# Convolution module: neighbouring channels in neighbouring partitions, its vectors fetched as rows and turned by TensorE

## What was changed

Output channel m * 128 + p of the first product now stands in partition p of chunk m, so each weight block is 128 neighbouring columns. The weights of the second product are fetched in the matching order of rows. The small vectors (two halves of the first bias, 31 rows of taps, depthwise bias, LayerNorm weight and bias) are fetched as 36 rows of 1024 numbers into 36 partitions, in the phase before and ahead of the large weights; TensorE turns them with 8 transposes ahead of the norm's, and ScalarE copies the result out of the accumulator bank between the squares of the norm and its modulation.

```diff
+        CONV_ROWS = 2 + CONV_W + 3
+        CROW_AT = TT * D + KC * (T + 2 * PAD) + KC * T
+        conv_rows = W[0:CONV_ROWS, CROW_AT:CROW_AT + D]
 
         def load_conv_weights(sp, low):
             v = pw1_w[0].rearrange("(p k) n -> p k n", k=KC)
             if low:
+                sp.dma_start(conv_rows[0:2, :], pw1_b[0].rearrange("(s n) -> s n", s=2)).then_inc(cvec_in, 16)
+                sp.dma_start(conv_rows[2:2 + CONV_W, :], dw_w[0]).then_inc(cvec_in, 16)
+                for a, src in enumerate((dw_b, conv_ln_w, conv_ln_b)):
+                    sp.dma_start(conv_rows[2 + CONV_W + a:3 + CONV_W + a, :], src).then_inc(cvec_in, 16)
                 sp.dma_start(pw1_low, v[:, PW1_HIGH:KC]).then_inc(pw1_in, 16)
-                sp.dma_start(PW2, pw2_w[0].rearrange("(p k) n -> p k n", k=KC)).then_inc(pw2_in, 16)
+                sp.dma_start(PW2, pw2_w[0].rearrange("(k p) n -> p k n", k=KC)).then_inc(pw2_in, 16)
...
-            b1 = carve(2 * KC).rearrange("p (s k) -> p s k", s=2)
-            taps = carve(CONV_W * KC).rearrange("p (w k) -> p w k", w=CONV_W)
-            vec = carve(3 * KC).rearrange("p (a k) -> p a k", a=3)
+            columns = carve(CONV_ROWS * KC).rearrange("p (k r) -> p k r", k=KC)
+            b1 = columns[:, :, 0:2].rearrange("p k s -> p s k")
+            taps = columns[:, :, 2:2 + CONV_W].rearrange("p k w -> p w k")
+            vec = columns[:, :, 2 + CONV_W:].rearrange("p k a -> p a k")
...
                 def _(sp):
-                    with nc.allow_non_contiguous_dma("vectors by (p, k), rows for every partition"):
-                        sp.dma_start(b1, pw1_b[0].rearrange("(s p k) -> p s k", s=2, k=KC)).then_inc(cvec_in, 16)
-                        sp.dma_start(taps, dw_w[0].rearrange("w (p k) -> p w k", k=KC)).then_inc(cvec_in, 16)
-                        for a, src in enumerate((dw_b, conv_ln_w, conv_ln_b)):
-                            sp.dma_start(vec[:, a], pk(src[0])).then_inc(cvec_in, 16)
+                    with nc.allow_non_contiguous_dma("rows for every partition"):
...
                 def _(act):
-                    norm_act(act, ns, 1, 0)
-                    act.wait_ge(cvec_in, 80)
+                    square_rows(act, ns)
+                    act.wait_ge(rows_turned, 1)
+                    act.copy(columns, banks[7][:, 0:KC * CONV_ROWS].rearrange("p (k r) -> p k r", k=KC)
+                             ).then_inc(cvec_ready, 1)
+                    modulate_act(act, ns, 1, 0)
+                    act.wait_ge(cvec_ready, 1)
...
-                    dve.wait_ge(cvec_in, 80)
+                    dve.wait_ge(cvec_ready, 1)
...
                 def _(pe):
+                    pe.wait_ge(cvec_in, 80)
+                    for k in range(KC):
+                        last = pe.transpose(banks[7][:, k * CONV_ROWS:(k + 1) * CONV_ROWS],
+                                            conv_rows[:, k * P:(k + 1) * P], ident[0:CONV_ROWS, 0:CONV_ROWS])
+                    last.then_inc(rows_turned, 1)
                     norm_pe(pe, ns)
...
-                                last = pe.matmul(banks[m][:, s * T:(s + 1) * T], PW1(k)[:, s * D + m:(s + 1) * D:KC],
+                                last = pe.matmul(banks[m][:, s * T:(s + 1) * T], PW1(k)[:, s * D + m * P:s * D + (m + 1) * P],
                                                  hT[:, k, :], start=(k == 0), stop=(k == KC - 1))
```

More of the change, by code:

```diff
@@ L1598, in build_encoder @@
         pw1_in, pw2_in = sem("pw1_in"), sem("pw2_in")
+        cvec_in = sem("cvec_in")
+        CONV_ROWS = 2 + CONV_W + 3
+        CROW_AT = TT * D + KC * (T + 2 * PAD) + KC * T
+        conv_rows = W[0:CONV_ROWS, CROW_AT:CROW_AT + D]
         def load_conv_weights(sp, low):
@@ L1610, in conv @@
             ns = norm_sems("conv_norm")
-            names = ("cvec_in gate_in pads_clear pw1_done sig_ready glu_ready tap_done diag_ready diag_used y_act "
+            names = ("rows_turned cvec_ready gate_in pads_clear pw1_done sig_ready glu_ready tap_done diag_ready diag_used y_act "
                      "mean_done cen_ready csq_ready var_done var_ready rs_ready yn_ready act_ready pw2_done own_dve ones_set").split()
-            (cvec_in, gate_in, pads_clear, pw1_done, sig_ready, glu_ready, tap_done, diag_ready, diag_used, y_act,
+            (rows_turned, cvec_ready, gate_in, pads_clear, pw1_done, sig_ready, glu_ready, tap_done, diag_ready, diag_used, y_act,
              mean_done, cen_ready, csq_ready, var_done, var_ready, rs_ready, yn_ready, act_ready, pw2_done, own_dve,
@@ L1619, in conv @@
             Y = carve(KC * T).rearrange("p (m t) -> p m t", m=KC)
+            assert wpos[0] == CROW_AT
             Ysq = carve(KC * T).rearrange("p (m t) -> p m t", m=KC)
             sig = carve(2 * T).rearrange("p (b t) -> p b t", b=2)
-            b1 = carve(2 * KC).rearrange("p (s k) -> p s k", s=2)
-            taps = carve(CONV_W * KC).rearrange("p (w k) -> p w k", w=CONV_W)
-            vec = carve(3 * KC).rearrange("p (a k) -> p a k", a=3)
+            columns = carve(CONV_ROWS * KC).rearrange("p (k r) -> p k r", k=KC)
+            b1 = columns[:, :, 0:2].rearrange("p k s -> p s k")
+            taps = columns[:, :, 2:2 + CONV_W].rearrange("p k w -> p w k")
+            vec = columns[:, :, 2 + CONV_W:].rearrange("p k a -> p a k")
             ones = carve(P)
```

## What the kernel has to compute

```python
def conformer_conv(h, pw1_w, pw1_b, dw_w, dw_b, ln_w, ln_b, pw2_w, pw2_b):
    a = h @ pw1_w + pw1_b                                   # (256, 1024) @ (1024, 2048)
    g = a[..., :D_MODEL] * jax.nn.sigmoid(a[..., D_MODEL:])
    y = lax.conv_general_dilated(g, dw_w[:, None, :], window_strides=(1,),
                                 padding=[(CONV_W // 2, CONV_W // 2)],   # CONV_W = 31
                                 dimension_numbers=('NWC', 'WIO', 'NWC'),
                                 feature_group_count=D_MODEL) + dw_b
    y = jax.nn.silu(layer_norm(y, ln_w, ln_b))
    return y @ pw2_w + pw2_b                                # (256, 1024) @ (1024, 1024)

x = x + g1 * conformer_conv(rms_norm(x, norm1_w) * (1 + sc1) + sh1, ...)
```

## Baseline

| what | value |
|---|---|
| median of three runs | 1505.33 us (1502.72 to 1506.05) |
| profiled execution, its own time | 1504.68 us |
| profiled execution, span of the trace | 1502.7 us |
| TensorE busy | 1413.5 us, 94% of the span |
| VectorE busy | 528.1 us, 35% |
| ScalarE busy | 277.2 us, 18% |
| L1798, matmuls of the first product | 256 records, 61.8 us busy |
| L1798, weight loads | 256 records, 61.5 us busy |
| L1757, taps on VectorE | 173 records, 69.1 us busy |
| DMA packets under 512 bytes | 23736 of 88159 |

### Its profile

The page is one execution under the profiler, slowest core; times in us unless marked ns, Lnnn a source line. Parts: engine busy times, 40 slices in busy tenths (PEclk is TensorE's granted clock), DMA queues, the critical chain, the costliest instruction groups (busy, mean ns, idle before and its releaser), DMA issues. The chain is left out here.

```text
span 1502.7 us, 18758 instructions
## 1 busy us (share of the span) xinstructions
PE 1413.5 (94%) x6860; PEld 745.0 (50%) x6860; DVE 528.1 (35%) x1227; ACT 277.2 (18%) x539; POOL 32.7 (2%) x41
## 2 busy tenths in 40 slices
PE   5997879999999999999969998899999999999996
PEld 1435346544445454545449853644545454545453
DVE  1366424232323232222335962522323222222223
ACT  1025311111111111111112341211111111111111
POOL 3011000000000000000000000000000000000000
PEclk8999989999999999999989999899999999999998
DMA  9966764899999999999780475669999999999990
GB/s 350 355 238 213 311 241 194 336 405 419 418 408 415 409 418 413 410 420 409 325 320 29 155 263 220 266 271 400 416 420 396 422 417 401 422 418 413 409 404 30
DMA packets 88159, 510.93 MB, mean 340 GB/s; under 512 B 23736, under 2 KB 25831, under 8 KB 29359
## 3 DMA queue, kind: packets, MB, share of 16 engines
q1 hardware_dynamic: 84191, 507.81, 84.0%
q10 hardware_dynamic: 3552, 2.24, 0.5%
q0 software_dynamic: 368, 0.25, 0.1%
HBM read 507.20 MB, written 3.06 MB: 340 GB/s over the span
## 5 line engine op out<-in xcount | busy, mean ns | idle before, releaser
L1567 PE MATMUL bank<-ring,W 128*64 128x512 f32 x1056 | 241.1, 598 | 0.0
L1529 PE MATMUL bank<-ring,W 128*64 128x512 f32 x1088 | 239.3, 592 | 0.9 <-DVE W L1316 0.9
L1529 PE MATMUL bank<-ring,hT 128*64 128x512 f32 x1024 | 225.2, 592 | 0.0
L1409 PE MATMUL bank<-pick,split 128*128 128x256 f32 x1120 | 166.7, 292 | 0.0
L1374 DVE SCALAR_TENSOR_TENSOR split<-bank,W,split 128x512 fp32r<-128x512 f32 x132 | 99.1, 751 | 190.1 <-ACT split L1207 185.5
L1348 DVE TENSOR_TENSOR W<-W,bank 128x256 f32<-128x256 f32 x66 | 41.0, 621 | 353.8 <-ACT W L1197 353.8
L1529 PEld LDWEIGHTS bank<-ring,W 128*64 128x64 f32 x1088 | 78.9, 137 | 154.6 <-issue 154.6
L1529 PEld LDWEIGHTS bank<-ring,hT 128*64 128x64 f32 x1024 | 73.6, 137 | 146.2 <-issue 146.2
L1508 PE MATMUL bank<-split,pickT 128*128 128x512 f32 x528 | 140.7, 408 | 3.3 <-DVE split L1374 3.3
L1409 PEld LDWEIGHTS bank<-pick,split 128*128 128x128 f32 x1120 | 142.3, 190 | 1.0 <-issue 1.0
L1207 ACT ACTIVATE split<-bank,W 128x512 fp32r<-128x512 f32 x132 | 90.7, 687 | 244.3 <-PE bank L1567 244.3
(11 more groups left out here) (246 smaller groups left out, 1040.4 us busy)
## 6 DMA issues: line engine op xcount, KB each, us to landing
ring<-in_exp_w_gate SPq DMA_DIRECT2D x132, 1024.0 KB, 9.0
ring<-in_exp_w_up SPq DMA_DIRECT2D x132, 1024.0 KB, 11.4
ring<-in_exp_w_down SPq DMA_DIRECT2D x132, 1024.0 KB, 10.1
ring<-in_ada_w SPq DMA_DIRECT2D x48, 1024.0 KB, 6.8
ring<-in_pw_w SPq DMA_DIRECT2D x4, 2048.0 KB, 10.1
ring<-in_w_in SPq DMA_DIRECT2D x4, 1952.0 KB, 11.9
ring<-in_w_out SPq DMA_DIRECT2D x1, 4096.0 KB, 14.8
ring<-in_pw_w SPq DMA_DIRECT2D x1, 4096.0 KB, 16.5
```

The costliest lines, as they stand in the source:

```text
L1409: last = pe.matmul(bank[:, k * QS:(k + 1) * QS], h[:, t, kk * P:(kk + 1) * P], pick[:, v, t, :], start=(t == 0 and h is H_hi), stop=(t == ...
L1529: last = pe.matmul(banks[4][64 * b:64 * b + 64, :], xgT[v][:, k, c0:c0 + 64], gu(slot(2 * u + b), k), start=(k == 0), stop=(k == KC - 1))
L1567: last = pe.matmul(banks[6 + h][64 * b:64 * b + 64, :], UT[:, j, 64 * b:64 * b + 64], down(slot(2 * u + b), j, h), start=(j == 0), stop=(j ...
```

## Expected

TensorE was taken to bound the kernel where the change acts. A saving of 6.8 less 0.3, about 6.5 us or 0.43%, gave 1498.8 us, 8 in 10 between 1495.0 and 1502.0.

## On the chip

The edit hardly moved the run time (-0.37%).

The changed kernel took 1503.22 us (median of 22 runs), the kernel before 1507.43 us in 22 runs of the same series. The ratio is 0.9963, with a 95% interval of 0.9948 to 0.9978: 5.6 us less, between 3.3 and 7.8 us. The two medians are 4.2 us apart; the ratio leaves out two slow runs of the changed kernel (1557.73 and 2087.70 us, with a granted clock of 0.91 and 0.65 over the whole execution against 0.96 to 0.97 in the others).

The account below looks back on a forecast made before the run.

Parts of the forecast that it names:

- main cause: TensorE's first product: weight loads fall from 337 to 190 ns, the pace from 240 to 213 ns a record.
- The term of 6.8 us: TensorE's first product: 256 records at 27 ns less each take 6.8 us off TensorE's path.
- The way to the end: From the first product onward: the saving reaches the end, as TensorE's chain releases all later work; about 6.5 us.
- 7 us of room: VectorE's taps before the sum over channels: they end at 880.3 us, chunk 5 is needed later, leaving VectorE 7 us.
- The early vectors save nothing: ScalarE's wait of 6.40 us for the vectors before its diagonals: removing it saves nothing by itself.
- 0 to 0.5 us for the transposes of the rows: Eight small transposes and the copy, while TensorE and ScalarE wait for the norm: a cost of 0 to 0.5 us.
- The way to the other side: SyncE's queue, held back by rows and 4 KB pieces: first weights over 10 us late, 1509 us; slower had chance 0.04.

Follow-up runs that it names:

- second trace: The changed kernel run once more with no edit, beside the kernel before: 1503.19 us (12 runs), a ratio of 0.9959 (0.9945 to 0.9974).

## Looking back

### Why the prediction was right

It was right in direction, in size (0.43% forecast; 0.37% measured, 0.22 to 0.52%) and in its main cause, and it missed one cost. The closeness of the two figures is partly luck: the sum with its terms as measured is 4.2 us or 0.28%, also inside the interval. Its absolute figure of 1498.8 us, with a range of 1495.0 to 1502.0, was counted from a median before of 1505.33 us in three runs; with 22 runs that median is 1507.43 us and the one after is 1503.22 us, just above the range as written.

**The main cause: weight blocks of neighbouring columns.** The prediction said that TensorE's first product, 61.3 us without a gap, would pass from 240 to 213 ns a record because its weight loads would fall from 337 to 190 ns. With this edit alone in the kernel before, the loads took 190 ns, the pace was 216 ns, and the product took 55.1 us; with everything of the change but this (the old order of channels, blocks of every eighth column, vectors still fetched early as rows) the whole kernel stood at a ratio of 0.9992 (0.9974 to 1.0009), against 0.9959 (0.9945 to 0.9974) for the full change on the same chip. The gain is 6.2 us in the phase. The term of 6.8 us was 0.6 us too large: 213 ns came from 16 records whose first and last start were read to a tenth of a microsecond, and over 15 intervals that rounding alone is worth several nanoseconds, times 256. In the timeline the same 16 records give 216 ns (3.62 us less the last record's 0.38 us, over 15). The product of 256 and 27 ns is also 6.9 us and not 6.8.

The 32 bytes between neighbours of an old weight block are the reading that fits the longer loads. The Trainium skill, "SBUF — State Buffer", section "Door 1: The DMA port swizzle", says that SBUF is read in lines of 16 bytes and that each access which crosses into a new line pays. By that rule every element of the old blocks pays, and the trace agrees with 337 against 190 ns; other strides were not run here.

**The way to the end.** The prediction said that VectorE's taps had 7 us of room, so that the saving would pass on in full. Up to the LayerNorm's sum, which needs all channels, it did: with neighbouring columns alone the sum began 110.1 us after the release (the moment at which SyncE could issue the first fetch for the phase), instead of 116.8 us. With the whole change VectorE ended its taps at 881.53 us in the second trace of the changed kernel and TensorE began the sum at 883.15 us, so that VectorE had no say there either. But VectorE gains only from three of the eight chunks, and its lead over the sum shrank from 5.4 us to 1.5 or 1.6 us (about 2 us more until its chunk is asked for): much more off TensorE at this place would meet VectorE. Behind the sum single traces do not show the saving in full. To the next phase's first product the kernel with neighbouring columns alone took 172.4 instead of 177.6 us, 5.2 us less of 6.7; behind the sum the trace of before had the clock at half for 3.4 us and that one for 10.2 us.

**The early vectors save nothing.** So the prediction had it, since ScalarE's wait for them lay beside the product. It held: with the old vector fetches and only the columns changed, ScalarE waited 8.26 us for them and the phase was as quick as in any kernel.

**The step that failed: 0 to 0.5 us for the transposes of the rows.** The prediction put them into the time in which TensorE waits for the norm, and did not ask when the rows would land. TensorE's order has them ahead of the tokens' transposes, and the last row landed 10.5 us after the release, past the moment at which the tokens were ready (9.4 us). The product therefore began 16.3 us, in a second trace 16.2 us, after the release instead of 14.2: 2.0 to 2.1 us lost, four times the upper bound of the term. The phase's ledger is 6.2 less 2.0 to 2.1, about 4.2 us, which the second trace shows (the sum at 112.6 instead of 116.8 us) and which lies inside both measured intervals.

**Why the rows were late.** The 31 rows of taps go through one of the 16 DMA engines. Sent with nothing behind them, the 36 rows of vectors took 7.9 us to land, and over 3.6 us in the middle of that their packets kept 6.4% of 16 engines busy, which is one engine all the time, at 26 GB/s; with 6 MB of weights behind them it was 10.5 us. When the taps were sent as 16 and 15 rows with the same weights behind them, they kept 40.6% of the engines busy over 1 us and landed in at most 4.8 us, TensorE waited for no transfer, the product began 13.9 us after the release, and the kernel's ratio was 0.9933 (0.9908 to 0.9959). The Trainium skill, "DMA: Bandwidth & Descriptors", section "Why a DMA increments its semaphore by 16 and not by 1", states that a transfer uses the largest number of engines up to 16 that divides the slowest dimension of both sides. By that rule 31 rows use one engine, 16 use sixteen and 15 use fifteen, and the traces agree: 7.9 us alone as against at most 4.8 us in company.

**The way to the other side** was named as fetches that hold the first weights back by over 10 us, for two reasons: SyncE's queue and the 4 KB pieces of the second weights. The danger was real, the reason was not. The 2 MB of first weights landed 13.7 us after their issue instead of 7.0, 1 us before they would have delayed the product; with the taps split into 16 and 15 rows it was 7.2 us, and with the second weights in their old pieces but the taps in one transfer it was 13.2 us. It was the share of the weights that lay behind 31 rows on one engine.

**What stays open.** The whole kernel moves by a few microseconds with the moments at which the clock is granted, more than the phase's parts differ. The kernel with early rows and the old order started its product 1.9 us late in its trace, yet was not slower than before (at most 1.4 us by its interval); no run explains that. The split taps measured 10 us less than before, between 6.2 and 13.9 us; the 6.6 us that their phase shows at the sum lie inside. The half clock at the product's start, 1.8 us in one trace of the changed kernel and nothing in the other, may or may not be likelier when the rows are late.

### What to carry to other kernels

A stationary operand taken every eighth float32 element cost 24 ns a record here, with a moving operand of 256 columns; other widths and strides were not run. Compare its load time and pace with a contiguous one of the same shape in the same trace, and take the pace over many records. Ahead of an engine's in-order work, put only what has landed by then: a small transfer is priced by when it lands, not by its bytes. A fetch of 31 rows ran on one engine here and made the transfers issued behind it late too; two transfers of 16 and 15 rows cured both.

### What the runs showed of the hardware that was not expected

- 144 KB of rows took 7.9 us to land alone, and raised the landing of 2 MB behind them from 7.0 to 13.7 us and that of 4 MB from 16.5 to 23.3 us. A short tail showed it too: for the last microseconds of those 4 MB only some 23 to 26 GB/s flowed, the rate of the one engine with the rows alone.
- The granted clock rose from 0.50 to 1.00 between 3 and 9 us after TensorE resumed with transposes, in the same kernel once after 5 and once after 9 us. On this, the Trainium skill ("TensorE: Matmul & The Clock Gate", "What's actually happening") says that the number of slow matmuls varies from run to run; the two traces of the changed kernel agree, with 9 records in the product's first 3.6 us in one and 19 in 3.7 us in the other.
- Two kernels with altered numbers in the convolution took 15 to 20 us more, outside the part that was edited, since routing follows the data: 1072 instead of 1056 records in the experts' last product, and in the trace of one of them 576.6 instead of 556.1 us from the next phase's first product to the end. Where work depends on data, an edit that alters the values can be read only by its stage.
